# Handing eight weight transfers from SyncE's queue to ScalarE's in a hybrid decoder step

**Trace summary.** One profiled execution on the slowest core, in us unless ns is written; L12 is line 12 of the kernel. 1 busy time (PEld: TensorE's weight loads), 2 busy tenths in 40 slices (PEclk: granted clock), 3 DMA queues, 4 the chain that ended last, 5 costly groups with the idle time before them and its releaser, 6 DMA issues.

```text
span 837.4 us, 13566 instructions
## 1 busy us (share of the span) xinstructions
PE 810.7 (97%) x5526; PEld 490.3 (59%) x5526; DVE 414.2 (49%) x1043; ACT 173.8 (21%) x337; POOL 30.7 (4%) x89
## 2 busy tenths in 40 slices
PE   9999999999999999999999889999999999999995
PEld 7657777777667767767453443553554455355462
DVE  6377899864549676327643404412431441342503
ACT  3342011336421331014110111110111111011113
POOL 0000301600010000000000000000000000000000
PEclk9999999999999999999999999999999999999999
DMA  7323254232533502999999999999999999999994
GB/s 297 102 79 103 77 170 151 78 137 100 184 114 105 179 27 66 367 424 423 419 421 409 426 427 425 427 427 429 425 428 429 427 427 426 427 428 428 419 412 183
DMA packets 31776, 248.10 MB, mean 296 GB/s; under 512 B 3648, under 2 KB 4928, under 8 KB 18272
## 3 DMA queue, kind: packets, MB, share of 16 engines
q1 hardware_dynamic: 31568, 246.68, 72.9%
q10 hardware_dynamic: 144, 0.52, 0.2%
HBM read 242.27 MB, written 4.92 MB: 295 GB/s over the span
## 4 chain that ended last, share of the span: by engine, by line
PE 81%; DMA 8%; DVE 7%; ACT 2%; issue 1%; DVEq 0%; SPq 0%
PE psum L1252 29%; PE psum L662 13%; PE psum L1188 5%; PE psum L1301 5%; PE psum L673 5%; DMA sb_arena<-w_gu 4%; PE psum L1135 4%; DMA sb_spare<-w_gu 3%; PE psum L1106 2%; DVE sb_arena L1905 1%; DVE sb_arena L1902 1%; PE psum L1333 1%; PE psum L986 1%; PE psum L1182 1%; PE psum L1277 1%
## 5 line engine op out<-in xcount | busy, mean ns | idle before, releaser
L1252 PE MATMUL psum<-sb_arena 128*64 128x512 f32 (+1 forms) x1184 | 238.6, 593 | 3.4 <-DMA sb_arena<-w_gu 2.9
L1252 PEld LDWEIGHTS psum<-sb_arena 128*64 128x64 f32 (+1 forms) x1184 | 76.4, 130 | 150.9 <-issue 142.4
L662 PE MATMUL psum<-sb_arena 128*128 128x313 f32 (+2 forms) x480 | 127.2, 423 | 0.1
L2380 DVE TENSOR_TENSOR sb_arena<-sb_arena,psum 128x512 f32<-128x512 f32 x14 | 9.6, 688 | 204.2 <-PE psum L1252 204.2
L662 PEld LDWEIGHTS psum<-sb_arena 128*128 128x128 f32 x480 | 90.2, 190 | 34.5 <-issue 2.3
L2364 DVE TENSOR_TENSOR sb_arena<-sb_arena,psum 128x288 f32<-128x288 f32 x104 | 46.4, 454 | 60.2 <-PE psum L1301 57.8
L673 PE MATMUL psum<-sb_arena 128*128 128x288 f32 x256 | 67.6, 414 | 0.0
L1252 PE MATMUL psum<-sb_constant,sb_arena 128*64 128x512 f32 (+1 forms) x144 | 63.6, 593 | 4.0 <-DMA sb_spare<-w_gu 3.2
L1252 PE MATMUL psum<-sb_spare,sb_arena 128*64 128x512 f32 (+1 forms) x144 | 63.5, 594 | 0.0
L673 PEld LDWEIGHTS psum<-sb_arena 128*128 128x128 f32 x256 | 46.8, 190 | 17.7 <-issue 5.7
L2373 DVE STREAM_TRANSPOSE sb_arena<-sb_arena 32x64 f32<-32x64 f32 (+1 forms) x224 | 54.9, 245 | 2.9
(11 more groups left out here) (430 smaller groups left out, 876.0 us busy)
## 6 DMA issues: line engine op xcount, KB each, us to landing
sb_arena<-w_gu SPq DMA_DIRECT2D x44, 2048.0 KB, 34.6
sb_arena<-w_dn SPq DMA_DIRECT2D x18, 2048.0 KB, 35.5
sb_arena<-w_gu SPq DMA_DIRECT2D x16, 1024.0 KB, 20.8
sb_arena<-w_in SPq DMA_DIRECT2D x30, 512.0 KB, 3.5
sb_constant<-w_gu SPq DMA_DIRECT2D x6, 2048.0 KB, 30.3
sb_spare<-w_gu SPq DMA_DIRECT2D x6, 2048.0 KB, 34.8
sb_arena<-w_dn SPq DMA_DIRECT2D x20, 512.0 KB, 12.8
sb_arena<-w_gab SPq DMA_DIRECT2D x16, 512.0 KB, 3.6
```

The lines of the kernel that those rows point to most:

```text
L662: last = mm(bk(n % 2, N)[:, first_col(n):], w_ring[n % 2][:, k, :], (xw if n < 2 else xnT)[:, k, first_col(n):], start=(k == 0), stop=(k = ...
L1252: last = mm(bank[b][own_, :], rows[:, k, own_], weights(s, k), start=(k == 0), stop=(k == of - 1))
```

**Old kernel.**

- time, median of 3 runs: 840.41 us
- span of the profiled execution: 837.4 us
- TensorE matmul busy: 810.7 us (97%)
- VectorE / ScalarE busy: 414.2 us (49%) / 173.8 us (21%)
- expert weights: size of a load, issue to landing: 2,048 KB, 34.6 us
- DMA rate in the 20 slices of 21 us after 356 us: 409 to 429 GB/s
- chain of work that ended last: TensorE 81%, DMA 8%, VectorE 7%
- granted TensorE clock: 9 (tenths, rounded down) in all 40 slices

**Computes.**

```python
def token_mixer(xn, ...):
    P = xn @ p['w_in']
    ...
    yA, wkv = rwkv7_branch(rw_cur, rw_prev, wkv0, p)
    ...
    yB, conv, gdn = gdn_branch(qkv_raw, z, a_raw, b_raw, conv0, gdn0, segments, p)
    gA, gB = _split(gate_cols, (D_MODEL, D_MODEL))
    merged = jax.nn.sigmoid(gA) * (yA @ p['w_oA']) + jax.nn.sigmoid(gB) * (yB @ p['w_oB'])
    return merged @ p['w_o'], ...

def expert(acc, inp):
    wg, wu, wd, ge = inp
    h = jax.nn.silu(xt @ wg) * (xt @ wu)
    return acc + ge[:, None] * (h @ wd).astype(f32), None
```

**Change tried.** Tiles 10 to 15 of the output weights, and the last two tiles of `w_o`, are issued by ScalarE. SyncE issues tiles 4 to 9 and goes on to the expert weights. On ScalarE the six tiles stand ahead of the wait for the store of `gdn_s`; the two `w_o` tiles stand behind the first and the second square. On SyncE the load of the second group's first up weight (`load_part(1, 1, (2,))`) moves ahead of `load_part(0, 2, (1,), 1)`.

```diff
+OWN_OA = KD + 2
@@ sync: load_oa
                 for i in range(first, end):
-                    if i >= KD + 3:
-                        sp.wait_ge(S["ob_mm"], i - KD - 2)
-                    elif i >= 3:
+                    if i >= 3:
                         sp.wait_ge(S["oa_mm"], i - 2)
                     sp.dma_start(oa_ring[i % 3], dram["w_oab"][i % KD][:, i // KD]).then_inc(S[f"ld_oa{i % 3}"], 16)
@@ sync
             sp.dma_start(hT, dram["xT"][:, :, COL_S:]).then_inc(S["ld_x"], 16)
-            load_oa(4, 2 * KD)
+            load_oa(4, OWN_OA)
             sp.wait_ge(S["ch_y_sb"], 2 * NC)
             load_part(0, 0, (0,))
@@ sync
             load_part(0, 0, (1,), 1)
             load_part(0, 1, (0,))
-            for j in (6, 7):
-                sp.wait_ge(S["proj_done"], WO_T + j - 5)
-                sp.dma_start(w_ring[j % 2], dram["w_o"][j]).then_inc(S[f"ld_w{j % 2}"], 16)
             load_part(0, 1, (1,), 1)
             load_part(1, 0, (2,))
             sp.wait_ge(S["stores"], 16 * 5)
             sp.wait_ge(S["yB"], HG)
             load_part(1, 0, (3,), 1)
             load_part(0, 2, (0,))
+            sp.wait_ge(S["op_merge"], 2 * KD)
+            load_part(1, 1, (2,))
             sp.wait_ge(S["proj_done"], WO_T + 6)
             load_part(0, 2, (1,), 1)
-            sp.wait_ge(S["op_merge"], 2 * KD)
-            load_part(1, 1, (2,))
@@ scalar
+            for i in range(OWN_OA, 2 * KD):
+                if i < KD + 3:
+                    act.wait_ge(S["oa_mm"], i - 2)
+                else:
+                    act.wait_ge(S["ob_mm"], i - KD - 2)
+                act.dma_start(oa_ring[i % 3], dram["w_oab"][i % KD][:, i // KD]).then_inc(S[f"ld_oa{i % 3}"], 16)
+
             act.wait_ge(S["st_gdn"], 16)
             for j in range(KD):
                 act.wait_ge(S["h_done"], j + 1)
                 A(h_sq[:, j, :], hT[:, j, :], ACT.Square).then_inc(S["rms_sq"], 1)
+                if j < 2:
+                    act.wait_ge(S["proj_done"], WO_T + j + 1)
+                    act.dma_start(w_ring[j % 2], dram["w_o"][j + 6]).then_inc(S[f"ld_w{j % 2}"], 16)
```

**Outcome.** The kernel now needs 2.8% more time.

The changed kernel takes 864.15 us (median of 5 runs, 863.7 to 864.49) against 840.41 us before: 23.7 us more, ratio 1.0285 with a 95% interval of 1.0271 to 1.0298. In the changed kernel line 1106 (second branch) is line 1102, line 1135 (`w_o`) is 1131, line 1159 (transposes ahead of the experts) is 1155, and line 1252 (expert products) is 1248.

What follows compares the result with a forecast made beforehand. Around the change TensorE was taken to set the pace. A gain of 0 to 1 us from earlier expert weights against about 10 us lost to late tiles, all passed on, gave 850 us, range 839.5 to 862.

Steps and rivals of the forecast that it cites:

- The turn-taking: In the DMA queues: with turns row by row (2 KB against 16 KB), a 0.6 us tile takes about 5.5 us of service.
- The size of the loss: In the second branch: six tiles beside 2,048 KB weight transfers cost about 10 us, between up to 20 us and nothing.
- sharing by rows: Between both queues: six tiles take 33 us where TensorE needs 12, up to 20 us lost.
- by bytes: Between both queues: an even share by bytes lands a tile in about 3.3 us, and nothing is lost.
- the middle: In the second branch: a loss of about 10 us, taken between up to 20 us and nothing.
- The gain: At the expert weights: starting some 15 us sooner is used up by 446 us, gain 0 to 1 us.
- dry queue: After the issue at 444.31 us: the rate dips to 287 GB/s two microseconds later, taken as the queue having run dry.
- The rival: Near 480 us: even sharing, and earlier weights remove part of 5.9 us of waiting, giving 837 us; chance of faster 0.07.
- All of it passed on to the end: From the second branch to the kernel's end: the whole loss of about 10 us reaches the total time.

**Why the prediction was right in its direction and wrong in its size.**

Slower was forecast and slower it is, but 850 us with a range up to 862 us stood against 864.15 us.

**The main cause.** Six small weight tiles went to a second queue while the first queue carried expert weights, and each tile then took about 5.6 us of service instead of one every 1.94 us. With the expert weights held back until the tiles were through, the six tiles on ScalarE's queue were all on time and the kernel took 843.7 us; with the tiles beside the weights it took 864.15 us. The second branch's matmuls, 15.68 us before, took 38.35 us, and the first expert product began 23.6 us later.

**The turn-taking: right.** The prediction worked out 5.5 us of service per tile from 16 KB rows against 2 KB rows; the last three tiles began 5.6 us apart. With the same bytes in rows of 512 B the spacing rose to 18.7 us and the time to 877.1 us; with the expert weights in rows of 2 KB the time fell to 852.1 us. The Trainium skill ("DMA: Bandwidth & Descriptors", Queues, rings and completion order) says that a DMA engine goes round its queues packet by packet, about 9 to 17 descriptors each. The trace shows shorter turns, and the measurement decides: in the DMA packets 98 of 100 rows of the first late tile are followed by one 16 KB row of the other queue, and for 98 a tile row starts 0.68 to 0.70 us after their own start. Eight such pairs make the 5.5 us.

**The size of the loss: the step that failed.** The prediction had two mechanisms, sharing by rows (up to 20 us) and by bytes (nothing), and took "the middle, about 10 us". No mechanism gives the middle. Sharing by rows holds, and it gives the full amount: where 10 us were summed, this stage lost 22.7 us, 15.7 us of waiting (15.2 us of it for tiles) and 6.9 us of slower matmuls. The prediction's own 20 us would have given 860 us, close to the 861.0 us measured without the slower clock.

**A term that was missing: the clock.** Where TensorE waited, its granted clock fell: it means 0.75 from 336 to 364 us, and 0.66 from 400 to 405 us, a mix of the levels 2.4 and 1.2 GHz. The second fall came behind a stretch from 395 to 400 us in which TensorE was busy for 3.97 of 5 us. That stretch alone doesn't explain it: the kernel before has the same one (3.97 of 5 us from 372.57 us on) and kept 1.00 behind it. The Trainium skill ("TensorE: Matmul & The Clock Gate", What's actually happening) says that idling throttles the array to half its clock; the trace agrees, tile 15's eight matmuls taking 3.81 us instead of 1.94 us. With filler matmuls in the waits the clock stayed at 0.998 and the time was 861.0 us, so the clock was worth 2.9 us of the 23.7. The prediction had no such term, and it is what carried the time beyond 862 us.

**The gain: right, nothing.** The prediction said that an earlier start of the expert weights is used up by 446 us, since the ten homes fill and TensorE frees them no sooner. Two runs had the early start without late tiles: with the six tiles left unloaded the ratio to the kernel before was 0.9995 (0.9982 to 1.0008), and with the tiles parked in an unused expert home 0.9997 (0.9982 to 1.0012). With the tiles unloaded the DMA engines moved 5 GB/s from 388 to 393 us, where they move 429 GB/s in the kernel before: the homes were full, as forecast. The sign that the prediction took for a dry queue, 287 GB/s in the microsecond from 446 us, isn't one; the engines were 97% busy in it. The rival, 837 us from shorter waits near 480 us, didn't come. The other direction isn't free: with the expert weights started 3 us later the kernel before took 842.7 us (ratio 1.0028, 1.0016 to 1.0039). The kernel before starts them just soon enough.

**All of it passed on to the end: right.** 23.6 us were lost up to the first expert product and 23.7 us in the whole.

**What stays open.** The first tile beside the expert weights took 11.2 to 11.3 us from issue to landing, where 2.7 us alone and 8 turns of 0.6 us make 7.5 us; a tile issued together with the first expert load took 9.4 us. Most of the other 3.7 us stands ahead of the tile's first row, which started 4.6 us after the issue instead of 1.0 us, when 112 of the 128 rows of the first expert load had started. Why the rows don't alternate from the start isn't shown. The 0.9 us between 843.7 us (six tiles on ScalarE, late start) and 842.7 us (all on SyncE, late start) lie within the intervals.

**What to carry to other kernels.**

A small load that TensorE will soon need belongs ahead of the big prefetch in the same queue, not beside it in another one: a second queue gets its share by the number of rows, so here 2 KB rows beside 16 KB rows got about a ninth of the rate (256 KB in 5.6 us are 47 GB/s, of 429 GB/s in all). Before moving a prefetch forward, ask when its last buffer is freed; if the buffers fill and the DMA engines then idle, the earlier start buys nothing. And when two mechanisms give 0 and 20 us, forecast one of them, not 10, and add a term for the slower clock behind long waits (2.9 us here).

**What the runs showed of the hardware that I had not expected.**

- One late tile is dear: with only tile 15 late, 5.7 us of waiting became 10.1 us in the time (850.4 us), and 3.5 us of the difference are the clock, which fell in its own matmuls (3.97 us instead of 1.94 us) and again in the transposes 40 us later (3.27 us instead of 1.78 us). The transposes are in a stretch that ran at full clock when nothing was late. Why the later fall comes only then wasn't tried.
- ScalarE's queue is as quick as SyncE's when it is alone: tiles landed in 2.6 to 2.7 us from either.
